# ScalarE requests the last 21 merge weight blocks, SyncE goes on to the expert weights at merge 32

### What does this kernel compute?

```python
merged = (gate[:, :, 0] * (y_a @ w_branch[0])
          + gate[:, :, 1] * (y_b @ w_branch[1])
          + gate[:, :, 2] * (y_c @ w_branch[2]))      # gate = sigmoid(h @ w_in[:, gate columns])
h = h + merged @ w_out
def expert_block(args):                               # rows of one expert e
    xb, e = args
    return (jax.nn.silu(xb @ w_gate[e]) * (xb @ w_up[e])) @ w_down[e]
```

### What does the change do?

SyncE stops its merge loads at block 51 of 72 and goes on to the expert weights. The other 21 blocks are requested by ScalarE, between its evacuations of the merges, when the same products are done. TensorE frees the third expert slot after merge 32 (once GpSimd has finished merge 31) and no longer after merge 47. For this the gate and branch results of merges 32 to 47 are kept in `Y[:, 0]`, whose branch has been used up, and not in the tail that the third slot overlaps. The fourth slot is freed where it was.

```diff
+        N_LATE = N_MERGE + 51
@@ SyncE: merge_loads
                 for pair in range(4):
                     n = N_MERGE + 24 * turn + 12 * s + 3 * pair
+                    if n >= N_LATE:
+                        return
@@ TensorE
             pe.wait_ge(r_y, 1)
             pe.sem_inc(e_used, 2)
-            for u in range(32, 48):
+            merge_block(pe, 32)
+            pe.wait_ge(mg_done, 32)
+            pe.sem_inc(e_used, 1)
+            for u in range(33, 48):
                 merge_block(pe, u)
             pe.wait_ge(mg_done, 48)
-            pe.sem_inc(e_used, 1)
@@ ScalarE: merge_evac
+            gb, bb = merge_pair(u)
             if u >= 2:
                 act.wait_ge(mg_done, u - 1)
-            evac(act, m, GB[:, u % 2, :], ACT.Sigmoid, cols=SEQ)
-            evac(act, m + 1, BB[:, u % 2, :], cols=SEQ)
+            evac(act, m, gb, ACT.Sigmoid, cols=SEQ)
+            q, odd = divmod(u, 2)
+            if odd:
+                late_load(act, 3 * (q + 2), m + 1)
+            else:
+                late_load(act, 3 * (q + 1) + 1, m + 1)
+            evac(act, m + 1, bb, cols=SEQ)
+            if odd:
+                late_load(act, 3 * (q + 1) + 2, m + 2)
+
+        def merge_pair(u):
+
+            if u < 32:
+                return GB[:, u % 2, :], BB[:, u % 2, :]
+            return Y[:, 0, u % 2, :], Y[:, 0, 2 + u % 2, :]
+
+        def late_load(act, at, products):
+
+            n = N_MERGE + at
+            if n < N_LATE or n >= N_OUT:
+                return
+            assert uses_with(n - 4) == products
+            pair, what = divmod(at - 48, 3)
+            col = 256 * pair + 128 * (what // 2)
+            if what == 1:
+                src = w_branch[BRANCHES[2]].rearrange("(k p) n -> p k n", p=128)[:, :, col:col + 256]
+            else:
+                gate = IN0_GATE + D * BRANCHES[2] + col
+                src = w_in.rearrange("(k p) n -> p k n", p=128)[:, :, gate:gate + 128]
+            act.dma_start(ring[:, n % 4, :].rearrange("p (k n) -> p k n", k=src.shape[1]), src).then_inc(wld[n % 4], 16)
```

More of the change, by code:

```diff
@@ L1209, in pool_rest @@
                     dst = MG[:, j, :]
+                    gb, bb = merge_pair(u)
                     if turn == 0:
-                        pool.tensor_tensor(dst, GB[:, u % 2, :], BB[:, u % 2, :], ALU.mult).then_inc(mg_done, 1)
+                        pool.tensor_tensor(dst, gb, bb, ALU.mult).then_inc(mg_done, 1)
                     else:
-                        pool.tensor_tensor(BB[:, u % 2, :], GB[:, u % 2, :], BB[:, u % 2, :], ALU.mult)
+                        pool.tensor_tensor(bb, gb, bb, ALU.mult)
                         pool.drain()
-                        pool.tensor_tensor(dst, dst, BB[:, u % 2, :], ALU.add).then_inc(mg_done, 1)
+                        pool.tensor_tensor(dst, dst, bb, ALU.add).then_inc(mg_done, 1)
             pool.wait_ge(f_ld, 80)
```

### Where does the old version spend its time?

How to read it: one execution, slowest core, us unless ns; L and a number is a source line. 1 busy time by engine, 2 the same in 40 slices (tenths; PEclk the granted TensorE clock), 3 DMA queues, 4 the chain that set the end, 5 groups by cost and what they waited for, 6 DMA issues and landing times.

```text
span 2656.6 us, 38824 instructions
## 1 busy us (share of the span) xinstructions
PE 2461.8 (93%) x16446; PEld 1573.7 (59%) x16446; DVE 780.5 (29%) x1323; ACT 390.8 (15%) x861; POOL 87.9 (3%) x112
## 2 busy tenths in 40 slices
PE   6999988988999989888999798999999999999997
PEld 5999756666767878777888684333333333333332
DVE  5565631175254444000300002222222222222223
ACT  2100111321221200111100012111111111111111
POOL 0000000000000111000111000000000000000000
PEclk9999988899988999989899898999999999999998
DMA  5555422233323446222555734999999999999992
GB/s 153 145 170 173 132 79 64 64 102 107 96 66 105 140 116 182 67 81 65 146 160 186 274 127 178 403 405 403 398 399 404 403 402 403 404 403 400 398 404 115
DMA packets 339063, 592.74 MB, mean 223 GB/s; under 512 B 16944, under 2 KB 302000, under 8 KB 304864
## 3 DMA queue, kind: packets, MB, share of 16 engines
q1 hardware_dynamic: 316048, 566.16, 57.6%
q10 hardware_dynamic: 21616, 21.29, 2.4%
q0 software_dynamic: 1280, 3.54, 0.6%
HBM read 587.10 MB, written 3.87 MB: 222 GB/s over the span
## 4 chain that ended last, share of the span: by engine, by line
PE 87%; DVE 5%; DVEq 2%; DMA 2%; issue 2%; ACT 1%; ACTq 0%; POOL 0%; SPq 0%; POOLq 0%
PE bank L1683 29%; PE bank L1375 17%; PE bank L1708 9%; PE bank L1400 8%; PE bank L1354 5%; PE bank L1334 4%; PE bank L929 4%; PE bank L1342 1%; DMA arena<-in_w_out 1%; PE bank L819 1%; DVE arena L1577 1%; DVEq L1578 1%; DVEq L609 1%; DVE arena L558 1%; DVE arena L564 1%
## 5 line engine op out<-in xcount | busy, mean ns | idle before, releaser
L1683 PE MATMUL bank<-arena 128*128 128x256 f32 (+3 forms) x3712 | 864.2, 395 | 0.0
L1683 PEld LDWEIGHTS bank<-arena 128*128 128x128 f32 (+2 forms) x3712 | 713.1, 194 | 146.3 <-issue 27.7
L1375 PE MATMUL bank<-arena 128*64 128x512 f32 x2048 | 453.6, 595 | 0.0
L1375 PEld LDWEIGHTS bank<-arena 128*64 128x64 f32 x2048 | 141.4, 137 | 304.3 <-issue 304.3
L1577 DVE TENSOR_TENSOR arena<-arena,bank 128x512 f32<-128x512 f32 x264 | 169.7, 684 | 394.7 <-PE bank L1354 394.7
L1804 ACT ACTIVATE arena<-bank 128x256 f32<-128x256 f32 (+5 forms) x211 | 81.8, 388 | 1004.9 <-PE bank L1683 777.2
L1400 PE MATMUL bank<-arena 128*64 128x512 f32 x1024 | 226.8, 595 | 0.0
L1708 PE MATMUL bank<-tokens_upper,weights_upper 128*128 128x272 f32 (+3 forms) x624 | 181.8, 291 | 5.5 <-DVEq L1912 5.1
L1354 PE MATMUL bank<-arena 64*128 64x512 f32 x528 | 151.4, 651 | 32.3 <-DVEq L1578 31.5
L1708 PE MATMUL bank<-tokens_lower,weights_upper 128*128 128x272 f32 (+3 forms) x624 | 181.4, 291 | 0.0
L1708 PE MATMUL bank<-tokens_upper,weights_lower 128*128 128x272 f32 (+3 forms) x624 | 181.1, 290 | 0.0
(11 more groups left out here) (343 smaller groups left out, 1598.6 us busy)
## 6 DMA issues: line engine op xcount, KB each, us to landing
arena<-in_e_gate SPq DMA_DIRECT2D x64, 2048.0 KB, 7.7
arena<-in_e_up SPq DMA_DIRECT2D x64, 2048.0 KB, 12.2
arena<-in_e_down SPq DMA_DIRECT2D x64, 2048.0 KB, 11.7
arena<-in_w_in SPq DMA_DIRECT2D x116, 1024.0 KB, 5.2
arena<-in_w_branch SPq DMA_DIRECT2D x24, 1024.0 KB, 5.2
arena<-in_w_out ACTq DMA_DIRECT2D x16, 1024.0 KB, 7.6
arena<-in_w_q_up SPq DMA_DIRECT2D x8, 576.0 KB, 3.9
arena<-in_w_kv_up SPq DMA_DIRECT2D x4, 1024.0 KB, 4.9
```

Of the source, the lines that this page charges most:

```text
L1375: mm = pe.matmul(psum[2][64 * n:64 * n + 64, :], XGT[:, b, k, 64 * h:64 * h + 64], w[:, :, k, 256 * n:256 * n + 256], start=h == 0 and k = ...
L1683: mm = pe.matmul(psum[m % 2][0:rows, 0:cols], lhs, rhs, start=first, stop=last)
```

### How long did it take before?

| | |
|---|---|
| median of 3 runs | 2657.76 us (2656.77 to 2660.09) |
| the profiled execution: time, span | 2658.47 us, 2656.6 us |
| TensorE busy | 2461.8 us, 93% of the span |
| VectorE, ScalarE, GpSimd busy | 780.5, 390.8, 87.9 us |
| chain that ended last | TensorE 87%, VectorE 5%, DMA 2% |
| moved | 592.74 MB, 223 GB/s on average, about 400 GB/s in the expert loop |

### Did it help?

Change in run time: +0.24%.

The changed kernel took 2663.21 us against 2656.85 us for the kernel before (medians of 20 runs each, side by side): a ratio of 1.0024, 95% interval 1.0016 to 1.0033. It is slower by a quarter of a per cent, and the interval keeps clear of 1.

The account below looks back on a forecast made before the run. The prediction took TensorE to bound this stretch. It set +23 us lost in the merges against -22 us won ahead of the output products, and forecast 2659 us, range 2646 to 2671 us.

Parts of the forecast that it names:

- How the queues share: SyncE's and ScalarE's queues take turns by packet; expert packets are 16 times as long, so small packets crawl.
- The rate that the prediction took: ScalarE's queue beside the expert stream: some 16 packets a microsecond, then 58.
- When the burst ends and what comes late: Merges 32 to 35: expert stream ends about 1338, branch block lands near 1339, 11 us late, merge 35 starts near 1353.
- two ways to the same loss of 21 us: Merges 34 and 35: late branch block with router loads behind it, or ScalarE held until the stream ends; 21 us either way.
- the size of the two terms: Whole stretch: +23 us lost in the merges against -22 us won ahead of the output products.
- The loss: Merges, up to merge 35: 21 us lost and about 2 us more at a low clock, +23 us.
- The gain: Ahead of the output products: the 19.83 us wait for w_out and the slow clock after it go, -22 us.
- the early third slot: Expert loop: the third slot comes earlier, the fourth still behind the output products, so the loop starts no fuller.

Follow-up runs that it names:

- both late: Changed kernel with norm and router requests moved to merge 40 and the third slot freed after merge 47: 2651.78 us, ratio 0.9984 to the kernel before.

### Why was the prediction nearly right, and where it missed?

Each row is one kernel. "Stretch" runs from the end of merge 31 to the request of the fourth expert slot, in one execution; the ratio is that of the medians to the kernel before. "Router requests" are ScalarE's loads of the norm and router weights, which the changed kernel issues after merge 32. Times in us:

| kernel | gap in the merges | gaps ahead of the first two pairs of output products | stretch | against before | ratio |
|---|---|---|---|---|---|
| before | 0 | 19.8 | 310.4 | | 1 |
| changed | 22.4 | 2.1 | 316.0 | +5.6 | 1.0024 |
| router requests at merge 40 | 12.1 | 2.1 | 304.3 | -6.1 | 0.9974 |
| router requests in few packets | 13.8 | 2.1 | 311.8 | +1.4 | 1.0008 |
| third slot after merge 47 | 12.8 | 10.3 | 316.4 | +6.0 | 1.0023 |
| both late | 3.4 | 8.5 | 305.7 | -4.7 | 0.9984 |

**The main cause.** The change wins 19.9 us ahead of the output products and loses 25.3 us in the merges. It moves a burst of 12.6 MB of expert weights, on SyncE's queue, from the end of the merges to merges 32 to 35, and the gap that the burst makes in TensorE's work moves with it. ScalarE's requests now queue beside the burst. The issue of one of them, for the router weights w_re (2048 packets), took 27.4 us where it had taken 4.2; ScalarE evacuated nothing for 31.8 us, and TensorE stood still for 22.4 us until ScalarE's next evacuation. With the norm and router requests moved to merge 40, out of the burst's way, the gap was 12.1 us and the kernel took 2650.07 us against 2656.03; with the router weights fetched in 128 packets for each request and not 2048, in the same place, it was 13.8 us. So about 10 us of the 22 are lost to the router requests. What is left without them are waits for late blocks of merge weights.

**How the queues share.** The prediction read from the trace before that two queues take turns by packet, and that the small packets of the merge and router weights crawl beside expert packets of up to 16 KB. The trace after bears this out: 224 packets against 224 in 8 us, then 286 against 291, 3.01 MB against 0.30 MB, and 4512 small packets in 8 us once the burst was over. The Trainium skill, page "DMA: Bandwidth & Descriptors", section "Queues, rings and completion order", says that each DMA engine goes round its queues and changes over at packet boundaries, draining a packet before it switches. The counts above agree with it. The rate that the prediction took, 16 small packets a microsecond, was too low: its 129 packets in 8 us, against 220 of SyncE's, all moved in the last 5 of the 8 us. The two stretches of 8 us above have 28 and 36 a microsecond.

**When the burst ends and what comes late.** Forecast: the stream ends near 1338, the branch block of merge 34 (the weights of its second product) comes 11 us late, merge 35 starts near 1353. Measured: the stream ended near 1336, the block landed 31.6 us after its request, as forecast, about 11 us late, and merge 35 started 10.4 us after 1342.09, near 1352.5, in an execution that came to the end of merge 31 1.4 us sooner. That the landing came out so well with too low a rate is in part luck: 1048 packets had gone through ScalarE's queue by 1336 where the prediction had about 900 by 1338, and the block's 1024 were reached near the end of the stream by either count. With the router requests away, the wait for the branch block was seen bare, 11.3 us.

**The held engine.** The prediction gave two ways to the same loss of 21 us, the late branch block with what queues behind it, or ScalarE held at its request until the stream ends, and didn't choose. In the changed kernel it was the second: an evacuation of ScalarE ended TensorE's gap, 4 us after the late block had landed. The two run side by side and don't add up. The late blocks alone cost 12.1 us, as the kernel with the router requests at merge 40 shows, and not 21. The hold alone can make a gap: with the third slot freed after merge 47 the branch block was hardly late, and 12.8 us of gap were left, ended by an evacuation. With the router requests moved as well, 3.4 us were left.

**The step that failed: the size of the two terms.** The forecast was +23 us for the loss in the merges against -22 for the gap won back ahead of the output products, no change to speak of; it came to +25.3 against -19.9. The loss: from the end of merge 31 to that of merge 47 it is 165.7 us before (1300.39 to 1466.11) and 191.1 us after (1299.03 to 1490.09), 22.4 us of gap and 3.0 us of slow clock, while the forecast had 21 and 2. The clock was granted at 0.50, which is 1.2 GHz, while TensorE had nothing to do, and 0.62 on average in the 10 us in which it started again. The gain: the gap ahead of the output products was forecast to go, and 2.14 us of it stayed, in which TensorE waits for GpSimd's last multiply and add of merge 47; before, this wait was hidden under that for the w_out weights. So 17.7 us of gap and 2.2 us of slow clock were won, not 22. The difference, +5.4 us, is nearly the measured slowdown (5.6 us in the stretch, 6.4 us in the medians).

**What the early third slot is worth.** By itself nothing: with it freed after merge 47 again the kernel took 2661.67 us, ratio 1.0023, as the changed one. The gap in the merges shrank by 9.6 us and the output products lost 9.9 us. With the router requests out of the way it may be worth a little: 2650.07 us with the early slot, 2651.78 without, and stretches of 304.3 and 305.7 us. The intervals of the two ratios overlap (0.9963 to 0.9984 and 0.9975 to 0.9994), so that isn't shown.

**What stays open.** Why ScalarE was still held 15 us with few packets for each router request was not found. Nor is it shown how the 10 us of the router requests divide between the held engine and the router's packets ahead of the next merge blocks in the queue.

### What carries over to other kernels?

Before a prefetch is moved, look at what else goes out in its new window, in packets and not in bytes: while a burst of large packets ran on one queue, another got one small packet through for each large one (224 against 224 here). An engine that both requests transfers and evacuates products is a risk in that window, as a request that takes long to issue stops the evacuation too (27.4 us here); move the requests with many small packets (here 2048 for 256 KB) out of the window first. And when a gap is removed, look for the next wait that it had hidden.

### What did the hardware show that I had not expected?

A request's issue can hold its engine for 27.4 us; the merge weights did it too, 18.0 us for a block of 2048 packets. The block of 2048 packets just ahead of that one, itself behind 1024 packets, had taken only 0.37 us, so what is already queued matters. But a count of packets alone doesn't explain the hold: w_re in 128 packets, behind 1024 packets of a ring block, 128 of the norm weights and 128 of the router's other weights, still took 5.9 us to issue, and the small bias request after it 4.6 us.

The first small packets moved only some three microseconds after their request: requested at 1306.02, none before 1309. A block requested at 1352.07, with the burst over, had 120 packets moved between 1353 and 1354. In the 2 us after 1310 it was 47 of them against 48 large ones.
